# A decoder layer's expert stage: two gathers issued earlier, one addition moved behind a low half

### Which function is being tuned?

```python
def block(args):
    hx, ix, gx = args                      # 128 tokens, their 128 picks, their gates
    u = jnp.take(u_tab, ix, axis=0)
    act = jax.nn.gelu(jnp.einsum('td,tkd->tk', hx, u), approximate=False)
    vv = jnp.take(v_tab, ix, axis=0)
    return jnp.einsum('tk,tkd->td', gx * act, vv)
out = lax.map(block, (hb, ib, gb))         # 4 blocks of 128 tokens
```

### What does the change do?

The two buffers of activations made ahead move to where the four mask tiles of the mixer lie, which are no longer read by then. The first two gathers are issued on GpSimd behind the low halves of units 92 and 93 of 96, once the picks of all blocks and the one-hot products are done; the wait for the stored activations falls away, and the loop over gathers has its first round unrolled. On VectorE, in the light groups, the third addition of each half (m = 2) moves from step 0 to step 1 and from step 4 to step 5, behind that step's low half. The dot products of the light groups move from steps 5 and 6 to 6 and 7.

```diff
+FIRST_ROWS = (EARLY - 4, EARLY - 3)
...
-        tri = sb("tri", [P, P])
-        ones = sb("ones", [P, P])
-        band = sb("band", [P, 2 * P])
-        mask_now = sb("mask_now", [P, 2 * P])
+        masks = sb("masks", [P, 6 * P])
+        tri, ones, band, mask_now = masks[:, 0:P], masks[:, P:2 * P], masks[:, 2 * P:4 * P], masks[:, 4 * P:6 * P]
...
-        pre_gel = at(SPREAD + 4 * OH * NKEY + 3 * DT, 2, DT)
+        pre_gel = masks.rearrange("p (a b) -> p a b", a=2)
...
-            pool.wait_ge(topk_done, TB)
-            pool.wait_ge(g_ps, DT // 4 + HOTS * OH // 4)
-            pool.wait_ge(pre_split, EARLY)
-            for i in range(2):
-                pool.wait_ge(acts_stored[i], 16 * (AHEAD * GT // 2))
...
+            for n in range(EARLY):
+                pool.wait_ge(pre_high, n + 1)
+                part = pre_parts[n % PRE_SPLITS]
+                nc.gpsimd.tensor_tensor(part[:, 1, :], pre_raw[:, n % PRE_RAWS, :], part[:, 0, :].bitcast(F32), ALU.subtract).then_inc(pre_split, 1)
+                if n in FIRST_ROWS:
+                    if n == FIRST_ROWS[0]:
+                        pool.wait_ge(topk_done, TB)
+                        pool.wait_ge(g_ps, DT // 4 + HOTS * OH // 4)
+                    gathered(u_tab, FIRST_ROWS.index(n), FIRST_ROWS.index(n), FIRST_ROWS.index(n))
+
+            pool.wait_ge(pre_split, EARLY)
...
-                with pool.Fori(0, (end - start) // 2) as i:
+                if not start:
+                    picked(2, 0, 0, n, len(FIRST_ROWS))
+                with pool.Fori(0 if start else 1, (end - start) // 2) as i:
                     picked(2, i * (4 * n) + 2 * picks_to(start), i * (2 * n) + picks_to(start), n)
...
-            PICK_STEPS = {... ("ahead", 2, 2): ((2, 3), (5, 6)), ...
+            PICK_STEPS = {... ("ahead", 2, 2): ((2, 3), (6, 7)), ...
...
                         for m in range(DB):
-                            if j == 0 and not g.second:
+                            after = 1 if m == DB - 1 and g.kind == "ahead" else 0
+                            if j == after and not g.second:
                                 add_values(g, 1, m, g.unit(0), True)
-                            if j == 4 and g.kind != "last":
+                            if j == 4 + after and g.kind != "last":
                                 add_values(g, 0, m, g.unit(4))
```

More of the change, by code:

```diff
@@ L523, in decoder_layer @@
         gm = at(GM, 2, DT // TG, GT * TG, base=below_parts)
-        pre_gel = at(SPREAD + 4 * OH * NKEY + 3 * DT, 2, DT)
-        assert SPREAD + 4 * OH * NKEY + 5 * DT <= 20 * K and STAGE + 2 * NKEY * TG <= PARTS + WP
+        pre_gel = masks.rearrange("p (a b) -> p a b", a=2)
+        assert SPREAD + 4 * OH * NKEY + 3 * DT <= 20 * K and STAGE + 2 * NKEY * TG <= PARTS + WP
         pre_raw = wt
@@ L821, in gathered, with picked @@
                 ).then_inc(ring_full[slot], 16)
-            def picked(sets, rows, picks, n):
+            for n in range(EARLY):
[8 more added lines that the diff above has]
+            pool.wait_ge(pre_split, EARLY)
+            def picked(sets, rows, picks, n, begun=0):
                 for c in range(sets):
@@ L827, in picked @@
                         for q in range(n):
+                            if (c, t) == (0, 0) and q < begun:
+                                continue
                             at_row = 2 * n * c + t * n + q
@@ L1787, in add_row @@
                 nc.vector.scalar_tensor_tensor(acc_v, ring[slot], w4[:, q:q + 1], acc_v, ALU.mult, ALU.add).then_inc(row_used, 1)
-            PICK_STEPS = {("start", 0, 2): ((), ()), ("second", 2, 2): ((4, 5), (6, 7)), ("ahead", 2, 2): ((2, 3), (5, 6)), ("first", 2, 5): ((4, 5), (7, 8, 12, 13, 14)),
+            PICK_STEPS = {("start", 0, 2): ((), ()), ("second", 2, 2): ((4, 5), (6, 7)), ("ahead", 2, 2): ((2, 3), (6, 7)), ("first", 2, 5): ((4, 5), (7, 8, 12, 13, 14)),
                           ("full", 5, 5): ((0, 4, 5, 6, 7), (8, 12, 13, 14, 15)), ("full", 5, 6): ((0, 4, 5, 6, 7), (8, 11, 12, 13, 14, 15)),
```

### What did one profiled run look like?

One profiled execution on the slowest core, in us unless ns is written; L12 is line 12 of the kernel. 1 busy time (PEld: TensorE's weight loads), 2 busy tenths in 40 slices (PEclk: granted clock), 3 DMA queues, 4 the chain that ended last, 5 costly groups with the idle time before them and its releaser, 6 DMA issues.

```text
span 3216.6 us, 44152 instructions
## 1 busy us (share of the span) xinstructions
PE 3084.1 (96%) x16144; PEld 2677.8 (83%) x16144; DVE 2477.7 (77%) x3478; ACT 1086.9 (34%) x1670; POOL 1035.8 (32%) x734
## 2 busy tenths in 40 slices
PE   6999999999899999999999999999999999999996
PEld 4778887666689999987777899899999989999994
DVE  2397655645879999968878777888888888888858
ACT  1323545432443433332222233323232332323332
POOL 0110000000036463533232233445555454555400
PEclk9999999999899999999999999999999999999998
DMA  9786114474244545559888788888999889998853
GB/s 363 287 306 223 60 60 158 157 264 181 73 160 147 188 160 190 185 193 311 288 285 282 265 275 302 299 320 307 337 333 336 323 315 341 326 337 311 306 188 142
DMA packets 277726, 795.09 MB, mean 247 GB/s; under 512 B 118272, under 2 KB 138960, under 8 KB 230864
## 3 DMA queue, kind: packets, MB, share of 16 engines
q1 hardware_dynamic: 218816, 465.73, 43.4%
q0 software_dynamic: 50560, 317.87, 25.9%
q10 hardware_dynamic: 8208, 9.56, 0.8%
HBM read 750.07 MB, written 43.02 MB: 247 GB/s over the span
## 4 chain that ended last, share of the span: by engine, by line
PE 70%; DVE 20%; DMA 5%; issue 3%; ACT 2%; SPq 1%; POOL 0%; DVEq 0%; POOLq 0%; ACTq 0%
PE ps L2280 25%; PE ps L2351 25%; PE ps L2001 12%; DVE arena L1738 4%; PE ps L2254 2%; DVE arena L1735 2%; DMA arena<-in_w_ada 1%; DVE arena L1763 1%; DVE split L1848 1%; DVE arena L1301 1%; DMA below_parts<-in_v_tab 1%; PE ps L2025 1%; DMA arena<-in_u_tab,arena 1%; PE ps L1960 1%; PE ps L2060 1%
## 5 line engine op out<-in xcount | busy, mean ns | idle before, releaser
L2351 PE MATMUL ps<-split,w_parts 128*128 128x512 f32 x4536 | 1054.5, 392 | 26.0 <-DVE split L1848 25.9
L2351 PEld LDWEIGHTS ps<-split,w_parts 128*128 128x128 f32 x4536 | 848.4, 188 | 221.7 <-DVE split L1848 24.8
L2280 PE MATMUL ps<-h_parts,split 128*128 128x384 f32 x5376 | 948.7, 335 | 1.7 <-DVE split L1848 1.3
L2280 PEld LDWEIGHTS ps<-h_parts,split 128*128 128x128 f32 x5376 | 934.0, 188 | 6.8 <-DVE split L1848 3.0
L1161 ACT ACTIVATE split<-below_parts 128x1024 fp32r<-128x1024 f32 x414 | 439.6, 1062 | 1202.8 <-PE ps L2351 657.7
L1848 DVE TENSOR_TENSOR split<-below_parts,split 128x1024 fp32r<-128x1024 f32 x414 | 506.5, 1223 | 266.8 <-ACT split L1161 262.1
L815 POOL COPY arena<-arena 128x1 uint32 x256 | 213.4, 834 | 694.4 <-DVE arena L1787 391.8
L1768 DVE CUSTOM_DVE_ANT_0 arena<-arena 128x2048 f32<-128x2048 f32 x128 | 292.9, 2289 | 28.3 <-DMA arena<-in_u_tab,arena 28.2
L1787 DVE SCALAR_TENSOR_TENSOR arena<-arena 128x2048 f32<-128x2048 f32 x128 | 300.5, 2348 | 4.4 <-DVE arena L1779 2.2
L818 POOL DMA_INDIRECT arena<-in_v_tab,arena x128 | 267.0, 2086 | 104.4 <-POOL arena L815 103.1
L1288 DVE TENSOR_TENSOR win_parts<-arena,win_parts 128x512 fp32r<-128x512 f32 (+2 forms) x208 | 128.4, 629 | 205.0 <-ACT win_parts L869 195.5
(11 more groups left out here) (290 smaller groups left out, 3312.8 us busy)
## 6 DMA issues: line engine op xcount, KB each, us to landing
below_parts<-in_u_units SPq DMA_DIRECT2D x256, 512.0 KB, 3.6
below_parts<-in_v_tab SPq DMA_DIRECT2D x256, 512.0 KB
arena<-in_w_ada SPq DMA_DIRECT2D x96, 1024.0 KB, 7.3
arena<-in_w_slices POOLq DMA_DIRECT2D x56, 512.0 KB, 4.7
gates_by_expert<-arena SPq DMA_DIRECT2D x24, 1024.0 KB, 4.7
below_parts<-gates_by_expert SPq DMA_DIRECT2D x32, 768.0 KB
arena<-in_w_out POOLq DMA_DIRECT2D x32, 512.0 KB, 5.3
acts_ahead<-arena ACTq DMA_DIRECT2D x48, 192.0 KB, 2.1
```

What stands on the lines that cost most here:

```text
L2280: ins = nc.tensor.matmul(ps[:, 6 + b, 0:DT], lhs[:, cols], h2_parts[:, rhs, k, :], start=k == 0 and n == 0, stop=k == KT - 1 and n == 2)
L2351: ins = nc.tensor.matmul(ps[:, g.bank_of(half, m) + b, :], w_parts[:, buf, lhs, i, m * P:(m + 1) * P], rhs[:, b * 512:(b + 1) * 512], star ...
```

### How fast was the old version?

| What | Value |
|---|---|
| measured, 3 runs | median 3214.2 us, 3210.31 to 3218.29 |
| span of the profiled execution | 3216.6 us |
| PE (TensorE matmul) busy | 3084.1 us, 96% |
| DVE (VectorE) busy | 2477.7 us, 77% |
| ACT (ScalarE) busy | 1086.9 us, 34% |
| POOL (GpSimd) busy | 1035.8 us, 32% |
| matmuls of the `v` units | 1054.5 us, idle before them 26.0 us |

### What did the forecast say?

The prediction took TensorE, multiplying value units, as the bound between about 1430 and 1830 us. Its terms, 7.2 + 3 + 11 = 21 us, gave 3214.2 - 21 = 3193 us, 8 times in 10 between 3182 and 3207.

### Faster or slower?

Run time went down by 0.64%.

| What | Before | After |
|---|---|---|
| median | 3216.24 us | 3191.64 us |
| lowest to highest of 4 runs | 3210.31 to 3218.61 us | 3189.72 to 3199.44 us |
| ratio, 95% interval | | 0.9936, 0.9921 to 0.9951 |
| span of the profiled execution | 3216.6 us | 3191.7 us |
| value matmuls, idle before them | 26.0 us | 11.0 us |

The kernel is faster by 0.64%, 16 to 25 us by the interval; the two traces differ by 24.9 us.

A forecast was written before the change was run, and what follows sets the result against it.

The forecast's parts named there:

- What bounds the stage: Between about 1430 and 1830 us TensorE bounds the kernel, idle only where VectorE delivers low halves late.
- The first hole of TensorE: At the first gather's dot product TensorE idles 7.17 us; issuing the gather some 25 us earlier saves all 7.2 us.
- the clock behind it: After the hole, granted clock of 0.73 and 0.76 in two stretches of 6 and 7 us; counted as 3 us gained.
- The short waits behind three additions: Low halves wait behind three additions, costing TensorE 12.1 us in 25 waits; most vanish, 11 us gained.
- The later dot product keeps the added load out of the same step: On VectorE, the later dot product avoids sharing a step with the moved third addition; no gain of its own counted.
- The group where additions of rows and of values stand close: There the second wait (2.85 us) shrinks but one appears behind the next low half; nothing counted.
- The way to the other side: Gathers share DMA engines with read-back, first value unit up to 10 us late, new waits: about 3225 us; slower 0.04.

### Why was the prediction right, and which terms were off?

I forecast 3193 us, 21 us less than before; measured were 3191.64 us, a ratio of 0.9936 (0.9921 to 0.9951), 16 to 25 us less. The main cause is the move of the third addition together with that of the dot products: with this part alone the kernel ran at 0.995 (0.9931 to 0.9969) of the time before, and the last 79 of the stage's 88 value units (18 matmuls each) took about 331.0 us instead of 346.6, as in the full change (330.5). TensorE's waits for late low halves, 25 there before with 12.1 us of idle time in the rows, were 4 after with 3.7. The early gathers alone ran at 0.998 (0.996 to 1.0), with the first nine value units at 43.8 us instead of 51.2. The unit times here are from one trace of each kernel.

- **What bounds the stage: right.** The forecast took TensorE as the bound of the light groups, idle only where VectorE delivers a low half late. From the first value unit to the first unit of `u` the time went from 397.8 to 373.1 us, and everything behind it took 1388.2 and 1388.3 us. What was won there was kept.
- **The first hole of TensorE, counted at 7.2 us, and the clock behind it, at 3: right in mechanism, too large in sum.** The first nine value units went from 51.2 to 42.6 us in the full change, 8.6 us instead of 10.2, and to 43.8 with the early gathers alone, 7.4 us. The hole left, but GpSimd now issues the two gathers of `v` rows earlier too, the gathers run at the same time as the read-back of gates and activations, and this put a new wait of 1.69 us ahead of the third unit. The Trainium skill's page "DMA: Bandwidth & Descriptors", section "Issuing engines are not separate DMA queues", says that transfers started by ScalarE, SyncE or GpSimd run on the same 16 DMA engines and interleave; the trace agrees, VectorE's wait for the first read-back being 8.37 us instead of 2.64. The forecast also put both stretches of low clock down to the hole. Only the first was: between them the clock was 1.00 (1456 to 1463 us), and the second stands behind a later wait of 2.85 us. With the gathers alone it stayed, 0.81 behind a wait of 2.84 us, and 72 matmuls took 18.48 us, against 16.88 where the clock was 1.00. In the full change that wait is 1.71 us and the clock 1.00 throughout.
- **The short waits behind three additions, counted at 11 us: the term that was mis-sized; with the later dot products, which were counted at nothing of their own, it measured 16.1 us (346.6 - 330.5).** I took the idle time of the rows, 12.1 us in 25 waits, as what the waits cost. With the additions alone put back, 20 waits with 8.3 us of idle time in the rows stretched every four units from 16.6 to 17.26 or 17.32 us, about 0.7 us a wait. Part of the difference hides in busy time: a matmul's row lasts 389 ns (median), while matmuls in a row follow each other every 99.75 / 432 = 0.231 us, so at each stop the tail of the last one, 0.16 us, counts as busy and overlaps with nothing. That makes 0.57 of the 0.7 us; where the rest goes is not shown. The Trainium skill's page "TensorE: Matmul & The Clock Gate", section "Single matmul latency", gives a warm bf16 matmul a constant of about 166 ns beyond its columns; the 0.16 us here, of float32 matmuls whose ends the profile models, lies near it. Of the 16.1 us, 11.0 went with the additions (341.5 with them alone put back, 330.5 after), 3.3 with the later dot products (344.8 to 341.5), and 1.8 lie between the kernel before and the one with the early gathers alone, where VectorE's order is the same.
- **"The later dot product keeps the added load out of the same step": right, and worth far more than I thought.** With the dot products put back the kernel ran at 0.9995 (0.9976 to 1.0013): no gain clear of noise was left, and the 79 units took 350.5 us. ScalarE waited 104.9 us for values between 1490 and 1800 us, after the change 38.5, and the rows show the loads of the next units asked for behind a gather instead of ahead of it; that this order is the reason was read from the rows and not tested. Most of the gain needs both moves: on top of the gathers the later dot products alone bring 3.3 us, the additions alone cost 5.7 (350.5 - 344.8), both bring 14.3.
- **The group where additions of rows and of values stand close, at no gain: right for the waits, wrong for the clock.** A wait of 2.85 us became one of 1.71 and one of 0.62. But with the clock at 1.00 behind them the seven units from the third to the ninth took 32.53 us, against 34.15 with the gathers alone, a gain of 1.6 us.
- **The way to the other side, gathers that cross the read-back and delay the value units by up to 10 us: it happened in small (1.69 us), and is real.** With the first gathers issued some 15 us later, behind the last low half, TensorE stood 7.03 us waiting behind a read-back and the ratio was 0.9959 (0.9941 to 0.9976).

That the sum came so near is in part luck: by the traces one term was 1.6 us too large and the other 5.1 us too small, so that they partly cancel.

What stays open is the exact worth of the gathers. The hole was 7.17 us in the trace before and 1.95 us in a run with the same gathers, whose first row landed sooner. By the ratios the gathers bring about 0.2% alone and 0.14% (0.995 to 0.9936) on top of the rest, with intervals that overlap.

### What carries over to other kernels?

Where a bounding engine stops often and shortly, count the stops and measure from start to start over a stretch, with and without a stop; the idle time in the rows was 0.4 us where the stop cost about 0.7. Before work is put behind a producer on the critical path, add up what the next steps then hold, and look at which transfers the move brings close together: with the dot products a step earlier the kernel lost nearly all its gain, and loads were asked for 0.9 us behind a gather instead of 3.2 us ahead. And an early transfer is safe only if it is over before the next small transfer that someone waits for, or if what it crosses has slack.

### What was not expected of the hardware?

- After a stop of 1.95 us (additions and dot products alone) 18 value matmuls took 5.99 us at a clock of 0.72, after one of 2.84 us (gathers alone) 72 took 18.48 us with the clock at 0.81 in a stretch of it; after one of 1.71 us (kernel after) 18 took 4.37 us. The length of the stop does not decide it alone: after another stop of 1.95 us, at 1687.21 us of the kernel before, 18 took 4.43 us at a clock of 1.00.
- Two gathers of 1 MB issued at 1408 and 1414 us raised VectorE's wait for a read-back of 192 KB from 2.64 to 8.37 us, and cost TensorE nothing there; four gathers issued between 1423.02 and 1429.97 us, ahead of the next read-back, cost it 7.03 us.
- The same first gather was used 9.9 us after its issue in one execution and 5.6 us after it in another.
